# Decays in two items with the bias on GpSimd, the last three tiles of the output projection by column quarters, the residual of the result on GpSimd

## The chip, the cores and the metric

The kernel runs on 8 cores of one Trainium2 chip, all with the same program and each with its own part of the data. A core has five engines that run beside each other and wait for each other by semaphores: TensorE (PE, matmuls and transposes into the eight PSUM banks), VectorE (DVE), ScalarE (ACT), GpSimd (POOL, which also issues the loads of weights) and SyncE (SP, which issues the other transfers). Each engine works through its own instructions strictly in the order in which they were written. Time is device microseconds of the slowest core.

## What is computed

One layer of a hybrid decoder, for a prompt of 4 x 2048 tokens (each core has 1024 of them, and the 1024 before them for the state) and 128 running sequences with one new token each (16 for each core). The part that the change touches, cut from the reference:

```python
g = -exp(a_log) * softplus(a_in + dt_bias);  beta = sigmoid(b_in)
gc = cumsum(g, axis=-1)                               # in chunks
decay = exp(where(tril, gc[..., :, None] - gc[..., None, :], -inf))
lmat = where(strict, einsum('bhncd,bhnsd->bhncs', k * beta, k) * decay, 0)
sol = triangular_solve(lmat + I, rhs)                 # rhs from v, k, beta
intra = where(tril, einsum('bhncd,bhnsd->bhncs', q, k) * decay, 0)
...                                                   # state from chunk to chunk, gated norm -> o_a; pooling -> o_b
mix = concatenate([o_a, o_b]) @ w_out
x = x + rmsnorm(mix, norm_post_mix)
hm = rmsnorm(x, norm_pre_mlp)
ff = square(relu(hm @ w_up)) @ w_down
y = x + rmsnorm(ff, norm_post_mlp)
```

## The kernel before

**Delta rule.** A chunk is 128 tokens of four heads. There are 32 chunks (items n = 0 to 31): 16 over the tokens before the core's own, where only the state is wanted, and 16 main ones. Two lanes (n even and odd) work beside the input projection. For a chunk the items are, in this order: gK (product of keys, times the masked decay, giving A; GpSimd makes Y = I - A), gI, and six levels of gW (TensorE, copied by ScalarE, L1765) and gZ (TensorE, then VectorE's Y = 2Y - Z, L1477), by which the triangular system is inverted. After the third level gk (decayed keys and queries on GpSimd), gD and gQ are put in, and gf, the decay of chunk n + 2 of the same lane. Then gX, gy, gS, go, gB, gR, gF carry the state on and give the output.

Item gf: SP loads the cumulated decays of the chunk, broadcast over the partitions (L2013), into Ep; ScalarE takes the exponential Eb (L1713); GpSimd adds the mask, a large negative number outside the triangle (L1925); ScalarE takes four exponentials of 128 columns, one for each head with that head's bias (L1719), into DTB; in main chunks GpSimd makes DTBs by the strict mask (L1930). DTB or DTBs go into gK, DTB into gQ, Eb into gk. The whole of gf stands at one place of each engine's order.

**The order of the items** is made before the kernel is built by a planner (`Order`): it merges the lanes, the chain and the projection, with a table of assumed times for each item (`STEP`) and a list of what each item needs (`needs`). Every engine follows the one list that it gives. After it come the stages below, whose order is written out by hand.

**Output projection** (`tables`, list `out`; TensorE L918, the sample tile L915). Tile p is one of nine of the core's tokens: 0 to 6, then the 16 sample tokens (p = 7), then tile 7 (p = 8). Each has four column quarters n4 of 512, each 16 matmuls into one bank. Tiles 0 and 1 go together, quarter by quarter; then each tile with its four quarters. The weights of the first quarters lie in the buffers `wbuf`; the loads of the up projection's weights (GpSimd, L1882) take these buffers when their last quarter has been read, three units ahead. ScalarE copies each bank to `ffr` (three buffers, L1830) and after the fourth quarter takes the mean square (`square_in`, L1799 to L1803). VectorE scales and adds the residual (`post`, L1256 and L1258), SP stores the tile to `y_mid` and loads the next residual, ScalarE takes the second mean square (`square_mid`, L1816 to L1820), VectorE scales to bf16 (`scale_mid`, L1520), TensorE transposes (`norm_mid`, L1130, two tiles later) and VectorE copies to the transposed input `hT2` (`hT_mid`, L1529). The sample tile is in four parts that TensorE adds (`combine`, L897) and VectorE copies back (`merge`, L1268).

**MLP.** Eight groups of up projection (`feat`, L864; ScalarE's relu L1807, VectorE's square L1503) and down projection (`tok`, L877; VectorE adds the banks to `ffa`, L1572). In the first group the blocks go by tokens: four feature blocks for tokens 0 to 346, which need the transposed tiles 0 to 5 (6 tiles), four for the next 347, and from the ninth on all tiles are needed. The first two weight loads serve the first twelve blocks. ScalarE's relus stand behind the last `square_mid`.

**Result.** In the last group the down projection goes tile by tile, order 8, 0, 1 to 7. After the additions of tile t, VectorE runs `final` for tile t - 1 (sample tile after tile 1): it waits for the residual's load, scales and adds it by `post`. The list FIN (0, 8, 1, ..., 7) numbers these k = 0 to 8. SP's list is: load k, then store k - 1 behind its residual, so that load k stands behind the store of k - 2, with four buffers `xf`.

## Time and profile before

| | us |
|---|---|
| median of 3 runs | 2197.86 (2194.06 to 2199.7) |
| profiled execution | 2194.49 |
| its span on the slowest core (7) | 2192.7 |
| spans of the other cores | 2166.8 to 2189.4 |
| busy TensorE / VectorE / ScalarE / GpSimd | 1818.6 / 1084.4 / 819.6 / 279.5 |

The profile is of one execution on the slowest core. Times in its rows are us from the span's start unless ns stands there. An arrow names what ended the idle time ahead of an instruction. The stages are: projection and delta rule to about 1060 us, output projection to 1202, MLP to about 2110, result to the end. TensorE's share is high in the MLP and lower ahead of it.

### The profile page before, as it was taken

The page shows a single profiled execution, that of the slowest core. Times are in us where ns is not written, and L with a number is a line of the kernel's source. Part 1 is how long each engine was busy: PE and PEld are TensorE (multiplying, and loading weights), DVE is VectorE, ACT ScalarE, POOL GpSimd, SP SyncE. Part 2 cuts the span into 40 slices and gives each one's busy share as a digit, 9 for nine tenths or more (in the row PEclk, how much of TensorE's full clock was granted, in tenths as well). Part 3 has the DMA queues.
Part 4 walks back from the last instruction along what each step waited for, and adds up shares of the span by engine and source line. Part 5 has one row for each costly group of instructions (what it writes and reads, how often), then busy time and mean ns, then how long its engine had stood idle before and what let it go on. Part 6 is the DMA issues. An engine that isn't in the chain of part 4 may idle for free.

```text
span 2192.7 us, 37042 instructions; the slowest of 8 cores (2166.8 to 2192.7 us)
## 1 busy us (share of the span) xinstructions
PE 1818.6 (83%) x12592; PEld 1098.6 (50%) x12592; DVE 1084.4 (49%) x1864; ACT 819.6 (37%) x1759; POOL 279.5 (13%) x265
## 2 busy tenths in 40 slices
PE   3667857786878778876798699999999999999895
PEld 2445535554655456554343455555464646464552
DVE  4667867674577534554155234333334242423258
ACT  3757857765787654423344100101010101010122
POOL 1011211112332222212000000000000000000100
PEclk9889979997999888976799899999999999999998
DMA  9233461343333416226455677768685767676947
GB/s 202 39 72 49 83 140 37 44 60 49 49 49 49 68 24 113 63 63 98 111 165 118 107 112 90 141 68 134 74 128 73 120 88 111 90 101 103 131 87 267
DMA packets 237851, 206.86 MB, mean 94 GB/s; under 512 B 7251, under 2 KB 222547, under 8 KB 231141
## 3 DMA queue, kind: packets, MB, share of 16 engines
q0 software_dynamic: 168544, 105.45, 39.4%
q1 hardware_dynamic: 69128, 99.05, 15.4%
q8 instruction: 109, 1.79, 0.3%
q14 instruction: 70, 0.57, 0.1%
HBM read 283.49 MB, written 27.75 MB: 142 GB/s over the span
## 4 chain that ended last, share of the span: by engine, by line
PE 60%; ACT 11%; DVE 10%; issue 9%; DMA 7%; POOL 2%; ACTq 0%; DVEq 0%; SPq 0%; POOLq 0%
PE pb L864 19%; PE pb L877 18%; PE pb L835 9%; PE pb L918 4%; DMA wbuf<-w_up 3%; DMA arena<-xall 2%; DVE arena L1187 2%; POOL arena L1925 1%; DVE arena L1477 1%; PE pb L1065 1%; ACT arena L1765 1%; ACT arena L1719 1%; ACT arena L1676 1%; PE pb L1061 1%; ACT arena L1616 1%
## 5 line engine op out<-in xcount | busy, mean ns | idle before, releaser
L835 PE MATMUL pb<-hT,wbuf 128*128 128x388 bf16 (+6 forms) x2688 | 497.0, 331 | 17.3 <-DVE arena L1187 11.8
L864 PE MATMUL pb<-arena,wbuf 128*128 128x347 bf16 (+1 forms) x3072 | 461.0, 314 | 26.4 <-DMA wbuf<-w_up 24.2
L877 PE MATMUL pb<-wbuf,arena 128*128 128x512 bf16 x1920 | 420.5, 379 | 9.6 <-DVE arena L1503 9.6
L864 PEld LDWEIGHTS pb<-arena,wbuf 128*128 128x128 bf16 x3072 | 301.6, 98 | 185.6 <-issue 30.3
L1807 ACT ACTIVATE arena<-pb 128x347 bf16<-128x347 f32 (+1 forms) x192 | 88.4, 460 | 804.5 <-PE pb L864 804.5
L835 PEld LDWEIGHTS pb<-hT,wbuf 128*128 128x128 bf16 x2688 | 264.8, 103 | 150.2 <-issue 50.1
L877 PEld LDWEIGHTS pb<-wbuf,arena 128*128 128x128 bf16 x1920 | 185.6, 98 | 240.8 <-issue 20.8
L1503 DVE TENSOR_TENSOR arena<-arena 128x347 bf16<-128x347 bf16 (+1 forms) x192 | 65.3, 342 | 348.3 <-ACT arena L1807 347.9
L1187 DVE SCALAR_TENSOR_TENSOR arena<-pb,pvec_sb,arena 128x384 f32<-128x384 f32 (+1 forms) x360 | 202.8, 568 | 19.1 <-ACT arena L1594 9.6
L1477 DVE SCALAR_TENSOR_TENSOR arena<-arena,pb 128x512 bf16<-128x512 bf16 x192 | 129.8, 682 | 109.9 <-PE pb L1065 109.5
L1572 DVE TENSOR_TENSOR arena<-arena,pb 128x512 f32<-128x512 f32 x140 | 92.7, 686 | 99.7 <-PE pb L877 99.7
L1765 ACT ACTIVATE arena<-pb 128x512 bf16<-128x512 f32 x192 | 111.7, 587 | 57.1 <-PE pb L1061 56.8
L1572 DVE TENSOR_TENSOR hT<-hT,pb 128x512 f32<-128x512 f32 x112 | 76.5, 687 | 104.1 <-PE pb L877 104.1
L1065 PE MATMUL pb<-arena 128*128 128x128 bf16 x768 | 80.2, 232 | 49.9 <-ACT arena L1765 49.1
L1882 POOL DMA_DIRECT2D wbuf<-w_up x32 | 36.6, 1143 | 550.9 <-PE pb L889 268.6
L1061 PE MATMUL pb<-arena 128*128 128x128 bf16 x768 | 79.4, 231 | 25.9 <-DVE arena L1477 18.0
L1065 PEld LDWEIGHTS pb<-arena 128*128 128x128 bf16 x768 | 56.9, 104 | 72.6 <-issue 65.2
L1061 PEld LDWEIGHTS pb<-arena 128*128 128x128 bf16 x768 | 57.1, 104 | 48.8 <-issue 40.2
L1594 ACT ACTIVATE arena<-pb,pvec_sb 128x384 f32<-128x384 f32 (+1 forms) x120 | 65.0, 541 | 36.0 <-PE pb L835 33.8
L1864 POOL DMA_DIRECT2D wbuf<-w_down x30 | 26.2, 874 | 406.9 <-PE pb L864 301.7
L1950 POOL TENSOR_TENSOR arena<-identb,arena 128x512 bf16<-128x512 bf16 x32 | 38.0, 1188 | 280.0 <-DVE arena L1462 279.9
L1606 ACT ACTIVATE arena<-arena 128x384 f32<-128x384 f32 (+2 forms) x144 | 69.9, 486 | 8.6
(253 smaller groups left out, 2077.4 us busy)
## 6 DMA issues: line engine op xcount, KB each, us to landing
wbuf<-w_up POOLq DMA_DIRECT2D x32, 1024.0 KB, 15.0
wbuf<-w_down POOLq DMA_DIRECT2D x30, 1024.0 KB, 11.4
wbuf<-w_in POOLq DMA_DIRECT2D x28, 1024.0 KB, 11.5
arena<-xall SPq DMA_DIRECT2D x24, 1024.0 KB, 9.2
arena<-gcd SPq DMA_DIRECT2D x32, 256.0 KB, 4.3
arena<-st_gdn SPq DMA_DIRECT2D x16, 512.0 KB, 4.2
y_mid<-arena SPq DMA_DIRECT2D x8, 1024.0 KB, 4.7
arena<-st_gdn SPq DMA_DIRECT2D x32, 256.0 KB, 9.1
```

The costliest lines, as they stand in the source:

```text
L835: ins = e.matmul(out=pb[b["ph"]][:, 0:n], lhsT=wbuf[s["unit"] % NW][:, kc * 256 + s["j"] * 128:kc * 256 + (s["j"] + 1) * 128], rhs=hT[:, k ...
L864: ins = e.matmul(out=pb[b["ph"]][:, 0:s["n"]], lhsT=wbuf[s["unit"] % NW][:, kc * 256 + s["j"] * 128:kc * 256 + (s["j"] + 1) * 128], rhs=hT ...
L877: ins = e.matmul(out=pb[b["ph"]][0:r, 0:n], lhsT=src[:, kc, s["t"] * 128:s["t"] * 128 + r], rhs=w[:, kc * n:(kc + 1) * n], start=(kc == 0) ...
L918: ins = e.matmul(out=pb[b["ph"]][:, 0:512], lhsT=mixT[:, kc, s["t"] * 128:(s["t"] + 1) * 128], rhs=w, start=(kc == 0), stop=(kc == 15))
L1061: heads(lambda h, s: e.matmul(out=o[:, s], lhsT=Yt[n % 4][:, s], rhs=IL[l][:, s], start=True, stop=True)).then_inc(gp[l], 1)
L1065: heads(lambda h, s: e.matmul(out=o[:, s], lhsT=Wb[l][:, s], rhs=Yt[n % 4][:, s], start=True, stop=True)).then_inc(gp[l], 1)
L1187: e.scalar_tensor_tensor(out=a, in0=ps[:, 1 + jj:1 + jj + s["n"]], scalar=cw, in1=a, op0=ALU.mult, op1=ALU.add).then_inc(p_tp, 1)
L1477: e.scalar_tensor_tensor(out=Yt[n % 4], in0=Yt[n % 4], scalar=2.0, in1=pb[it[2]][:, :], op0=ALU.mult, op1=ALU.subtract).then_inc(gd[l], 1)
L1572: e.tensor_tensor(out=dv, in0=dv, in1=pb[BANKS[s["bank"]]["ph"]][:, 0:512], op=ALU.add).then_inc(f_dn, 1)
L1606: e.activation(out=r, in_=r, func=AF.Exp, scale=-1.0).then_inc(p_si[v % 2], 1)
L1765: e.activation(out=Wb[l], in_=ps, func=AF.Copy).then_inc(ga[l], 1)
L1807: e.activation(out=upT[s["G"] % 2][:, s["fc"], s["c0"]:s["c0"] + s["n"]], in_=pb[BANKS[s["bank"]]["ph"]][:, 0:s["n"]], func=AF.Relu).then_ ...
```

## The change

**Decays.** gf keeps the load, the first exponential and the mask, and GpSimd then adds the bias of all four heads in a second addition, the bias broadcast over the columns. A new item gh, put in after the fifth of the six levels, holds one exponential over 512 columns and, in main chunks, the strict mask. The planner's table and needs follow.

**Output projection.** The last three tiles (6, the sample tile, 7) go together, quarter by quarter. Their normalisation starts when all twelve banks have been copied, one tile behind the other. The transposes of tiles 4 and 5 stand behind the second and third quarter of the three, those of tile 6 behind the first four feature blocks, those of the last two behind the first eight.

**Result.** For the first seven in FIN, VectorE only scales and GpSimd adds the residual; VectorE no longer waits for the residual's load there. The last two stay on VectorE. SP's stores wait for GpSimd's addition.

```diff
@@ the planner's lists and items
-FO_A = ["Em"]
-FO_B = ["Em", "DTBs"]
+FO_A = ["Em", "Eb"]
+FO_B = ["Em", "Eb", "DTBs"]
+            if l == 5 and n + 2 < 32:
+                n2.append(("gh", n + 2))
-            gf=(0, "A", 0.6, "P", 1.25, "A", 1.6, "P", 1.25), ...
+            gf=(0, "A", 0.6, "P", 2.5), gh=(0, "A", 0.65, "P", 1.25), ...
+        elif k == "gh":
+            r = [("gf", n)]
-            r = [blk("k", "pn4"), ("gf", n)] + ...
+            r = [blk("k", "pn4"), ("gh", n)] + ...
-    it += [("gf", 0), ("gf", 1)]
+    it += [("gf", 0), ("gf", 1), ("gh", 0), ("gh", 1)]
-    for p, n4 in [(p, n4) for n4 in range(4) for p in H2] + [(p, n4) for p in range(2, 9) for n4 in range(4)]:
+    for p, n4 in [(p, n4) for ps in ((0, 1), (2,), (3,), (4,), (5,), (6, 7, 8)) for n4 in range(4) for p in ps]:
@@ TensorE
-                if s["n4"] == 3 and s["p"] >= 2:
+                if s["n4"] == 3 and 2 <= s["p"] < 6:
                     norm_mid(s["p"] - 2)
+                if s["p"] == 8 and s["n4"] in (1, 2):
+                    norm_mid(3 + s["n4"])
...
             for s in UP[0:4]:
                 feat(s)
-            norm_mid(7)
+            norm_mid(6)
             for s in UP[4:8]:
                 feat(s)
+            norm_mid(7)
             norm_mid(8)
@@ VectorE, final and the loop over the tiles
+                if k < NPF:
+                    r = rows_of(i)
+                    e.wait_ge(z_ss, 10 + k)
+                    e.scalar_tensor_tensor(out=ffa[i][0:r, :], in0=ffa[i][0:r, :], scalar=zst[0:r, (9 + k) % 2:(9 + k) % 2 + 1], in1=nrm[0:r, :], op0=ALU.mult,
+                                           op1=ALU.mult).then_inc(z_st, 1)
+                    return
...
-                if p >= 1:
+                if p >= 1 and p != 6:
                     scale_mid(p - 1)
-                if p >= 2:
+                if p == 5:
+                    hT_mid(3)
+                    scale_mid(5)
+                    hT_mid(4)
+                    hT_mid(5)
+                elif 2 <= p < 5:
                     hT_mid(p - 2)
...
-            hT_mid(7)
-            hT_mid(8)
+            for p in (6, 7, 8):
+                hT_mid(p)
@@ ScalarE
-                    e.wait_ge(fo[l], FO_(n, "Em"))
-                    e.wait_ge(ab_dv, 14 if part else 5)
+                elif k == "gh":
+                    n = it[1]
+                    part, g, c, l = where(n)
+                    e.wait_ge(fo[l], FO_(n, "Eb"))
                     if n >= 2:
                         e.wait_ge(gd[l], V_(n - 2, "intra", "A"))
-                    for h in range(4):
-                        ins = e.activation(out=DTB[l][:, h * 128:(h + 1) * 128], in_=Ep[l][:, h * 128:(h + 1) * 128], func=AF.Exp,
-                                           bias=bia[part][:, ws(n) + h:ws(n) + h + 1])
-                    ins.then_inc(fa[l], 1)
+                    e.activation(out=DTB[l], in_=Ep[l], func=AF.Exp).then_inc(fa[l], 1)
...
+                if p == 8 and s["n4"] == 0:
+                    square_mid(5)
...
+            for p in (6, 7, 8):
+                if MID[p] == 8:
+                    e.wait_ge(z_cb, 4)
+                e.wait_ge(n_tr, 2 * (p - 1))
+                square_in(MID[p], p, ffr[p % 3], xbm[p % 2])
+                if p > 6:
+                    square_mid(p - 1)
             square_mid(8)
@@ GpSimd
+                    e.wait_ge(fo[l], FO_(n, "Em"))
+                    e.wait_ge(ab_dv, 14 if part else 5)
+                    e.tensor_tensor(out=h4(Ep[l]), in0=h4(Ep[l]), in1=bch(bia[part][:, ws(n):ws(n) + 4]), op=ALU.add).then_inc(fo[l], 1)
+                elif k == "gh":
...
+            for k in range(NPF):
+                i = FIN[k]
+                r = rows_of(i)
+                e.wait_ge(z_st, 10 + k)
+                e.wait_ge(z_x[k % 4], 16 * ((5 if k % 4 == 0 else 4) * (k % 4 < 2) + k // 4 + 1))
+                e.tensor_tensor(out=ffa[i][0:r, :], in0=ffa[i][0:r, :], in1=xf[k % 4][0:r, :], op=ALU.add).then_inc(z_pl, 1)
@@ SP, the loads and stores of the result
                     if k >= 4:
-                        e.wait_ge(z_dv, 9 + k - 3)
+                        e.wait_ge(z_pl, k - 3)
...
-                    e.wait_ge(z_dv, 9 + k)
+                    if k <= NPF:
+                        e.wait_ge(z_pl, k)
+                    else:
+                        e.wait_ge(z_dv, 9 + k - NPF)
```

## Rows read from the trace of the kernel before

**Rows 1.** Head of the profile's page: span of the slowest core.
```profile
span 2192.7 us, 37042 instructions; the slowest of 8 cores (2166.8 to 2192.7 us)
```

**Rows 2.** Busy us (instructions) of PE, PEld, DVE, ACT, POOL in the delta-rule stage.
```profile
100.00:1060.00 960.00, 707.02 (x6002) 495.52 (x6000) 586.82 (x1127) 591.74 (x1324) 206.52 (x177) 0.88 0.39 66
```

**Rows 3.** Waits of TensorE: line, releaser, us in total, times, longest.
```profile
PE pb L1065 <- ACT arena L1765: 49.1, 43, 8.3
PE pb L1039 <- DVE arena L1477: 35.0, 23, 4.8
...
PE pb L1130 <- DVE arena L1529: 6.7, 1, 6.7
```

**Rows 4.** Chain of waits from 100 to 1060 us, by line.
```profile
by line: PE pb L835 19.7%; issue 15.9%; DVE arena L1187 4.2%; POOL arena L1925 3.2%; DVE arena L1477 3.2%; PE pb L1065 3.0%; ACT arena L1765 3.0%; ACT arena L1719 2.8%; PE pb L1061 2.6%; DVE arena L1230 2.5%; ACT arena L1616 2.4%; PE pb L10
```

**Rows 5.** Timeline of one decay: start, us, engine, line, [idle before <- releaser].
```profile
603.08 0.63 ACT L1713 ACTIVATE arena<-arena 128x512 bf16<-128x512 f32 x1 [0.93 <-POOL arena L1943]
605.21 1.28 ACT L1719 ACTIVATE arena<-arena,bia 128x128 bf16<-128x128 f32 x4 [1.50 <-POOL arena L1925]
...
607.22 0.38 PE L1065 MATMUL pb<-arena 128*128 128x128 bf16 x4 [1.41 <-ACT arena L1765]
```

**Rows 6.** The mask addition by its line: count, min/median/max ns, first and last start.
```profile
L1925 POOL TENSOR_TENSOR arena<-arena,negs x16: 1150/1154/1690, 119.4 to 480.9; 128x512 f32<-128x512 f32 x16
```

**Rows 7.** Timeline of TensorE and GpSimd's loads around the up projection's start.
```profile
1192.14 2.28 POOL L1882 DMA_DIRECT2D wbuf<-w_up  x2 [134.15 <-PE pb L918]
...
1200.06 1.89 PE L918 MATMUL pb<-arena 128*128 128x512 bf16 x8
...
1215.39 6.73 PE L864 MATMUL pb<-arena,wbuf 128*128 128x347 bf16 x32 [12.55 <-DMA wbuf<-w_up]
1227.98 7.25 PE L864 MATMUL pb<-arena,wbuf 128*128 128x347 bf16 x32 [5.86 <-DMA wbuf<-w_up]
...
1248.37 0.90 PE L864 MATMUL pb<-arena,wbuf 128*128 128x346 bf16 x5 [2.16 <-DVE arena L1529]
```

**Rows 8.** Timeline of the last tile's normalisation on ScalarE and VectorE.
```profile
1203.05 1.91 ACT L1799 ACTIVATE arena<-arena 128x2048 bf16<-128x2048 f32 x1 [0.41 <-PE pb L1130]
...
1205.84 2.35 DVE L1256 SCALAR_TENSOR_TENSOR arena<-arena,zst 128x2048 f32<-128x2048 f32 x1 [5.63 <-ACT zst L1803]
...
1208.29 2.29 DVE L1258 TENSOR_TENSOR arena<-arena 128x2048 f32<-128x2048 f32 x1
1210.50 1.27 DVE L1520 TENSOR_SCALAR arena<-arena,zst 16x2048 bf16<-16x2048 f32 x1
...
1211.70 2.33 DVE L1529 TENSOR_TENSOR arena<-pb,pvec_sb 128x1024 bf16<-128x1024 bf16 x2
```

**Rows 9.** TensorE of core 1: end of the projection and ninth feature block.
```profile
1194.72 1.24 PE L918 MATMUL pb<-arena 128*128 128x512 bf16 x5
...
1229.28 0.89 PE L864 MATMUL pb<-arena,wbuf 128*128 128x346 bf16 x5 [2.16 <-DVE arena L1529]
```

**Rows 10.** Timeline of the result: one load, the last matmuls, VectorE behind them.
```profile
2133.11 0.43 SPq L2074 DMA_DIRECT2D arena<-y_mid  x1
...
2166.14 3.62 PE L877 MATMUL pb<-wbuf,arena 128*128 128x512 bf16 x16
...
2175.97 2.48 DVE L1572 TENSOR_TENSOR arena<-arena,pb 128x512 f32<-128x512 f32 x4
...
2183.46 2.35 DVE L1256 SCALAR_TENSOR_TENSOR arena<-arena,zst 128x2048 f32<-128x2048 f32 x1 [0.36 <-DMA arena<-y_mid]
```

**Rows 11.** Loads of the middle result: us from issue to landing.
```profile
DMA to landing us min/median/max: 6.7/8.3/9.8
```

**Rows 12.** VectorE's product L1203 by line; one of them beside a GpSimd product.
```profile
L1203 DVE TENSOR_TENSOR arena<-arena x48: 414/548/1474, 59.7 to 651.3; 128x384 f32<-128x384 f32 x32, 128x256 f32<-128x256 f32 x16
...
607.80 1.15 POOL L1938 TENSOR_TENSOR arena<-arena 128x512 bf16<-128x512 bf16 x1
...
608.39 0.98 DVE L1203 TENSOR_TENSOR arena<-arena 128x384 f32<-128x384 f32 x1
```

More of the change, by code:

```diff
@@ L269 @@
             pn0=(0, "A", 0.5), pn1=(0.3,), pn2=(0, "A", 0.53), pn3=(0, "A", 0.5), pn4=(0, "V", 0.55), pp=(0.4, "A", 0.6),
-            gf=(0, "A", 0.6, "P", 1.25, "A", 1.6, "P", 1.25), gK=(0.32, "V", 0.7, "P", 1.2), gI=(0.65, "A", 0.6), gW=(0.32, "A", 0.6), gZ=(0.32, "V", 0.7),
+            gf=(0, "A", 0.6, "P", 2.5), gh=(0, "A", 0.65, "P", 1.25), gK=(0.32, "V", 0.7, "P", 1.2), gI=(0.65, "A", 0.6), gW=(0.32, "A", 0.6), gZ=(0.32, "V", 0.7),
             gk=(0, "P", 2.4), gD=(0.32, "V", 0.7), gQ=(0.32, "V", 0.7), gX=(0.65, "A", 0.6), gy=(0.32, "A", 0.6), gS=(0.32, "V", 1.4), go=(0.65, "A", 1.2),
@@ L358, in needs @@
             r = [("ab3", p)] + ([("gQ" if n >= 18 else "gD", n - 2), ("gk", n - 2)] if n >= 2 else [])
+        elif k == "gh":
+            r = [("gf", n)]
         elif k == "gK":
-            r = [blk("k", "pn4"), ("gf", n)] + ([("gZ", n - 2, 5)] if n >= 2 else []) + ([("gB", n - 3)] if n >= 3 else [])
+            r = [blk("k", "pn4"), ("gh", n)] + ([("gZ", n - 2, 5)] if n >= 2 else []) + ([("gB", n - 3)] if n >= 3 else [])
             if n >= 19:
@@ L759, in build_program @@
         z_cb = sem("z_cb")
+        z_pl = sem("z_pl")
         w_l = [sem("w_l%d" % i) for i in range(3)]
@@ L765, in build_program @@
         FIN = [0, 8, 1, 2, 3, 4, 5, 6, 7]
+        NPF = 7
         UNIT_AT = [24 * G + x for G in range(8) for x in ((17, 23) if G == 0 else (2, 5, 8, 11, 17, 23) if G == 1 else (5, 11, 17, 23))]
@@ L1025, in _ @@
                     ins.then_inc(s_p, 1)
-                elif k[0] == "g" and k not in ("gf", "gk", "gB", "gF"):
+                elif k[0] == "g" and k not in ("gf", "gh", "gk", "gB", "gF"):
                     n = it[1]
@@ L1139, in _ @@
                         e.wait_ge(t_dv, 8)
-                if s["n4"] == 3 and s["p"] >= 2:
+                if s["n4"] == 3 and 2 <= s["p"] < 6:
                     norm_mid(s["p"] - 2)
+                if s["p"] == 8 and s["n4"] in (1, 2):
+                    norm_mid(3 + s["n4"])
                 if s["t"] == 8 and s["n4"] == 3:
-                    e.wait_ge(o_ev, 4 * s["p"] + 4)
+                    e.wait_ge(o_ev, s["i"] + 1)
                     for c in COMB[0:4]:
@@ L1447, in _ @@
                     e.tensor_copy(out=kep[:, 1, :, :], in_=smp[:, 8:16, :]).then_inc(s_v, 1)
-                elif k[0] == "g" and k not in ("gf", "gk", "gB"):
+                elif k[0] == "g" and k not in ("gf", "gh", "gk", "gB"):
                     n = it[1]
@@ L1832, in _ @@
                     e.wait_ge(o_ev, s["i"] + 1)
-                    if s["t"] == 8:
-                        e.wait_ge(z_cb, 4)
-                    if p >= 2:
-                        e.wait_ge(n_tr, 2 * (p - 1))
-                    square_in(s["t"], p, ffr[p % 3], xbm[p % 2])
-                    if p:
-                        square_mid(p - 1)
+                    if p < 6:
+                        if p >= 2:
+                            e.wait_ge(n_tr, 2 * (p - 1))
+                        square_in(s["t"], p, ffr[p % 3], xbm[p % 2])
+                        if p:
+                            square_mid(p - 1)
+            for p in (6, 7, 8):
+                if MID[p] == 8:
+                    e.wait_ge(z_cb, 4)
+                e.wait_ge(n_tr, 2 * (p - 1))
+                square_in(MID[p], p, ffr[p % 3], xbm[p % 2])
+                if p > 6:
+                    square_mid(p - 1)
             square_mid(8)
@@ L1925, in _ @@
                     e.tensor_tensor(out=h4(Ep[l]), in0=h4(Ep[l]), in1=bc4((negi if part else negs)[:]), op=ALU.add).then_inc(fo[l], 1)
+                    e.wait_ge(fo[l], FO_(n, "Em"))
+                    e.wait_ge(ab_dv, 14 if part else 5)
+                    e.tensor_tensor(out=h4(Ep[l]), in0=h4(Ep[l]), in1=bch(bia[part][:, ws(n):ws(n) + 4]), op=ALU.add).then_inc(fo[l], 1)
+                elif k == "gh":
+                    n = it[1]
+                    part, g, c, l = where(n)
                     if part:
```

## The prediction, made before the changed kernel was timed

> **What bounds the kernel now.** I read the head of the profile first [rows 1]: the time is that of the slowest core, 2192.7 us, and the fastest core needs 26 us less for the same program. The profiled execution took 2194.49 us, 1.8 more than its span and 3.4 less than the median of the runs. Then I read the busy times by stretch [rows 2]. In the delta-rule stage (100 to 1060 us) TensorE is busy 707 of 960 us, VectorE and ScalarE about 590 each and GpSimd 207: no engine is full, so what counts are the waits in TensorE's fixed order. The waits of TensorE [rows 3] show 49.1 us on ScalarE's copies of W and 35.0 us on VectorE's update of Y; the single 6.7 us is in the output projection. The chain of waits for the same stretch [rows 4] runs through the mask addition of the decays (L1925) for 3.2% and through their exponentials (L1719) for 2.8%, that is 31 and 27 us of 960. Last I read the timeline at the three places that change.
>
> **Decays.** ScalarE takes a decay in one piece today. After the exponential E of 0.63 us it stands still for 1.50 us until GpSimd has added the mask, then runs four exponentials of 128 columns in 1.28 us; only then come the copies queued behind it, and TensorE's wait of 1.41 us on such a copy follows [rows 5]. The program has 32 chunks. Twelve of TensorE's waits on the copies of W stand right behind such a piece, 20.5 us together; the one at 607 us is typical.
>
> The change puts E in the item gf and the masked exponential in gh, after the first five of the six levels. For each chunk it removes the wait of 1.50 and the four exponentials (1.28) and adds one exponential over 512 columns, which has the shape of E: 0.63, or about 0.5 of queue time. ScalarE gets back 1.50 + 1.28 - 0.50 = 2.28 us a chunk, 73 us in all. GpSimd gets one more addition, 32 x 1.154 = 37 us by the mask addition of the same shape [rows 6], lying beside idle time, since it is busy 22% of this stretch. Behind that addition on GpSimd wait the strictly masked decay, Y's first value and the gate product, each 1.15 us later; TensorE's waits on GpSimd were too short to be listed. SP's load of the next row of cumulated decays waits for the masked exponential as before, one chunk ahead. Bounds for what the time gains: nothing, if VectorE is next everywhere; 31 + 27 = 58 us, if all of the chain's two pieces go and nothing takes their place. I take the value near the twelve direct waits. With 2.28 us back each of them (1.7 on average) can vanish, but the next step of each level is VectorE's update of Y, on which TensorE already waits 35 us; I give a third back: 13 us. The list of items is rearranged by the planner with the new costs, which can cost or give some 8 us; that widens the range only.
>
> **Output projection.** Two waits of TensorE are at stake. One is the 6.7 us before the transposes of tile 5, because the short sample tile leaves VectorE no time [rows 3]. In the new order these transposes stand behind the second and third quarter of the last three tiles, with some 7 us of matmuls between them, and I count the wait as gone: the projection ends at 1201.95 - 6.65 = 1195.3 instead of 1201.95 [rows 7].
>
> The other is the first weights of the up projection. Two loads are issued at 1192.14, when the last tile has read its first quarter, with three banks to come that end 9.8 us later, so 3.3 each; TensorE has them at 1215.39 after a wait of 12.55 and at 1227.98 after 5.86 [rows 7], 23 and 36 us after issue. By quarters, the buffers come free with nine banks to come, six of them full: at least 20 us before 1195.3, by 1175. With the same 36 us both are there by 1211, and before the transposes that follow them can start (below). These waits of 18.4 us go.
>
> What is late next is the normalisation. The three tiles' squares, scales and residuals now begin only when ScalarE has copied the last of twelve banks, and follow one another through two engines. From that copy (1195.3 + 0.7 = 1196.0) with [rows 8]: square and the two small activations 2.7 (from 1203.05 until the scale at 1205.84), scale and residual 4.75, the four copies of the sample tile 2.6 (like four additions from the banks, 2.48 in [rows 10]), its square 2.8 and its 4.75, the scaling to bf16 1.35: 19, at 1215. Then the transposes of the first tile, about 2, the last tile's square 2.8 and 4.75, and its second square 2.9: 31.5 us. Then ScalarE takes the four relus that it has put off, which frees the bank for the seventh feature block; two blocks after a wait took 6.73 [rows 7], making 38.7; the transposes of the last two tiles, about 2, and the two copies to the transposed input (2.33) 4.3 more: 43.0. The ninth block starts at 1196.0 + 43 = 1239 instead of 1248.4, a gain of 9.4 on core 7. On core 1 the weights are early: its ninth block comes at 1229.28, only 33.3 us after the projection's end at 1195.96 [rows 9], and there the new order loses 43.7 - 33.3 - 6.65 = 3.8 us. But core 1 is 19 us ahead of core 7 at this block, and does not set the time. A core that waits a little less than core 7 may become the slowest; I take 8 us. Bounds: 3 us, if the store of tile 5 meets the early weight loads and holds the eviction of the third bank longer; 12, if the idle TensorE costs nothing.
>
> **Result.** VectorE falls behind TensorE at the end: the last matmul ends at 2166.14 + 3.62 = 2169.8, the last addition from the banks at 2178.5, and two more scales and residuals follow [rows 10]. Per tile it needs 2.48 + 2.35 + 2.29 = 7.1 us; with the residual on GpSimd 4.8. So VectorE would be 8 us earlier with the last additions. But the end hangs on SP too. SP issues load k only behind the store of tile k-2, in program order, and a load takes 6.7 to 9.8 us, median 8.3 [rows 11]. An addition of 2048 columns on GpSimd is not in the trace; by the 512-column row it is 4 x 1.154 = 4.6 us, between 2.29 (VectorE's) and 4 x 1.69 = 6.8. I take 4.6, from the same operation and type. Then two tiles cost 8.3 + 0.4 + 4.6 = 13.3 us in SP's loop, under TensorE's two tiles, but it starts late: the first residual ends 2.3 us later than VectorE's did, so the third tile's load leaves at 2133.11 + 2.3 = 2135.4, the ninth's three rounds later at 2175.3, and it lands at 2183.6. Today VectorE has it at 2183.46. The last two operations, 4.75 us, stay on VectorE and the end is where it was, 0.1 later. I put this edit at 1 us lost, bounds 6 gained (loads of 6.8) and 6 lost (loads of 9.8).
>
> VectorE and GpSimd do not run quite freely beside each other: a product of VectorE that takes 0.55 us in the median, and up to 1.47, took 0.98 at 608.39, where a GpSimd product had 0.56 us to go [rows 12]. The Trainium skill (SBUF - State Buffer, "Who interferes with whom") says that a VectorE instruction with two SBUF inputs and a GpSimd instruction that reads SBUF exclude each other, and the later one waits for all of the earlier. By the row a meeting costs 0.4 us; by the rule a scale of the result can wait for the rest of an addition of 4.6 us.
>
> **Sum.** 2194.5 - 13 - 8 + 1 = 2174.5 us for the profiled execution; the median of the runs was 3.4 above it: 2178 us.
>
> **Rivals.** *The freed ScalarE time is not needed*: TensorE then waits for VectorE instead, as the 35.0 us of [rows 3] suggest; the twelve direct waits speak against it. 2197.9 - 8 + 1 = 2191.
>
> *The chain gives more*: the mask addition leaves ScalarE's path altogether, 31 us by [rows 4]; the many short waits on VectorE speak against it. 2197.9 - 31 - 8 + 1 = 2160.
>
> *VectorE and GpSimd exclude each other*: in the result each scale meets an addition and waits for it, or the other way, so that SP's loop loses 2.35 on the first round and part of it later, 4 us instead of 1, and 3 of the 13 us are lost where 37 us of new additions meet products in the decays. 2184. It is the skill's rule above, for which the product at 608.39 speaks.
>
> *Slower: the masked decay comes too late.* gh stands one level before the end; in the sixteen main chunks the exponential (0.63), GpSimd's strict mask (1.15) and two handovers (0.5) make 2.3 us, which one level of W and Z just covers. If GpSimd has the other lane's two products before it (2.3 us), VectorE's first operation of the chunk waits that long, with everything behind it in VectorE's queue, copies of the convolution included. 16 x 2.3 = 37 us against the 20 gained: 2178 + 37 = 2215. It turns the sign from 20 / 16 = 1.25 us per chunk. GpSimd's 22% speaks against it.
>
> **How the numbers follow.** Forecast 0.45, alone 2168 to 2188; freed time unused 0.2; more from the chain 0.15; exclusion 0.1; late decays 0.1. A difference under 0.3% (6.6 us) can't be told from none. Faster: nearly all of the forecast, half of the unused case, all of the chain and most of the exclusion: 0.77. Same 0.15, slower 0.08. The range of 2160 to 2196 leaves out the late decays and half of the chain's case.
>
> **What would show it.** In the new trace ScalarE's waits of 1.50 us on the mask addition are gone and TensorE's 49.1 us on the copies of W have shrunk to about 30; the first weights of the up projection are issued over 20 us before the projection ends and TensorE does not wait for them, but has two gaps of 5 to 10 us before and between the fifth to eighth feature blocks; the last loads of the middle result land as late as now and VectorE waits for them. The prediction is wrong if the delta-rule stage is no shorter, if the ninth feature block starts more than 44 us after the projection, or if the end moves by over 6 us against the last matmul.

## The result: 52 us faster, where 20 were predicted

The kernel before took 2198.8 us in the runs beside it, the changed one 2147.0 (2146.3 to 2147.0). The ratio is 0.977, with an interval of 0.975 to 0.979, and the forecast of 2178 and its range are missed on the fast side. Ratios here leave out executions in which the cores of one die show a lower granted clock than the other. The head of the profile after, the busy times from 100 us to the start of its output projection, and TensorE's waits in the same stretch (line, releaser, us in total, times, longest), all of the slowest core:

```profile
span 2145.5 us, 37010 instructions; the slowest of 8 cores (2116.7 to 2145.5 us)
```

```profile
100.00:1016.50 916.50, 698.68 (x5990) 492.17 (x5988) 590.06 (x1123) 569.60 (x1223) 240.94 (x209) 0.87 0.41 68
```

```profile
PE pb L1071 <- ACT arena L1785: 22.9, 27, 5.1
PE pb L1067 <- DVE arena L1492: 22.2, 27, 2.1
PE pb L1045 <- DVE arena L1492: 21.6, 20, 2.3
```

The span is 47.2 us shorter than in [rows 1], and nearly all of that is gained before the output projection: on the slowest core it starts at 1016.5 us instead of 1061.0, and in the median over the eight cores at 1010.8 instead of 1060.0. On the slowest core the kernel before needed 707 us of TensorE in the 961 us from 100 us up to there [rows 2]; now it needs 699 in 916.5. So its idle time fell by 36 us and its busy time by 8, at nearly the same granted clock (0.88 and 0.87). The 49.1 us of waits on the copies of W became 22.9, the 35.0 us on the update of Y became 21.6 [rows 3]; the second line above, also a wait on the update of Y, stood at 18.0 before. GpSimd's busy time grew by the 32 additions of the bias (240.9 against 206.5).

ScalarE's waits on GpSimd's additions, before the change and after it (same columns):

```profile
ACT arena L1719 <- POOL arena L1925: 49.6, 32, 2.0
```

```profile
ACT arena L1741 <- POOL arena L1956: 2.9, 2, 1.7
```

The timeline of one decay after (start, us, engine, line), which answers to [rows 5]:

```profile
590.40 0.62 ACT L1734 ACTIVATE arena<-arena 128x512 bf16<-128x512 f32 x1
591.03 1.09 ACT L1785 ACTIVATE arena<-pb 128x512 bf16<-128x512 f32 x2
591.16 1.31 POOL L1953 TENSOR_TENSOR arena<-arena,negi 128x512 f32<-128x512 f32 x1
592.68 1.04 POOL L1956 TENSOR_TENSOR arena<-arena,bia 128x512 f32<-128x512 f32 x1 [0.20 <-POOL arena L1953]
...
603.40 0.62 ACT L1741 ACTIVATE arena<-arena 128x512 bf16<-128x512 f32 x1
```

The chain of waits from 100 to 1017 us, by line, which answers to [rows 4]:

```profile
by line: PE pb L841 22.1%; issue 15.0%; DMA wbuf<-w_in 4.6%; DVE arena L1196 4.2%; DVE arena L1492 4.0%; PE pb L1071 3.3%; PE pb L1067 3.3%; DVE arena L1239 2.6%; PE pb L1015 2.3%; ACT arena L1785 1.8%; DMA arena<-w_pool 1.8%; ACT arena L16
```

The mask addition (now L1953) and the decays' exponentials (L1741), 6% of the chain before, are no longer among the lines shown, the smallest of which has 1.8%. In the timeline, right behind the first exponential ScalarE runs two copies of W, where it stood still before. GpSimd adds mask and bias beside them, and the masked exponential follows 10 us later without a wait.

The middle stage, TensorE and GpSimd's loads of the first weights, which answers to [rows 7]:

```profile
1121.10 2.30 POOL L1910 DMA_DIRECT2D wbuf<-w_up  x2 [107.56 <-PE pb L924]
...
1148.97 1.89 PE L924 MATMUL pb<-arena 128*128 128x512 bf16 x8
...
1160.09 9.77 PE L870 MATMUL pb<-arena,wbuf 128*128 128x347 bf16 x48 [6.86 <-DVE arena L1283]
...
1183.40 7.70 PE L870 MATMUL pb<-arena,wbuf 128*128 128x347 bf16 x32 [6.65 <-ACT arena L1827]
...
1195.15 5.07 PE L870 MATMUL pb<-arena,wbuf 128*128 128x346 bf16 x22 [2.16 <-DVE arena L1544]
...
2029.12 30.00 PE L870 MATMUL pb<-arena,wbuf 128*128 128x347 bf16 x192 [10.49 <-DMA wbuf<-w_up]
```

The first weights are issued 29.8 us before the projection ends (1150.86), and nothing waits for them. The ninth block starts 44.3 us after that end. The last line is longer than before: late in the up projection this core waits 10.5 us for weights, where the slowest core before waited 5.8.

The end, VectorE and GpSimd, which answers to [rows 10]:

```profile
2083.44 6.43 POOL L2012 TENSOR_TENSOR hT<-hT,arena 128x2048 f32<-128x2048 f32 x1 [37.06 <-DVE hT L1274]
...
2087.80 4.23 DVE L1274 SCALAR_TENSOR_TENSOR hT<-hT,zst,arena 128x2048 f32<-128x2048 f32 x1
...
2124.26 4.50 POOL L2012 TENSOR_TENSOR arena<-arena 128x2048 f32<-128x2048 f32 x1 [1.36 <-DMA arena<-y_mid]
...
2130.44 2.35 DVE L1265 SCALAR_TENSOR_TENSOR arena<-arena,zst 128x2048 f32<-128x2048 f32 x1 [8.03 <-DMA arena<-y_mid]
```

VectorE is early now, but it waits 8.0 us for a load of the middle result. From the start of TensorE's last matmul to the end of VectorE's last addition the median over the cores is 21.2 us, and was 18.4; this stretch is meant below by the stretch behind the last matmul.

### The profile page after: what moved, and what is told of

Read it like the earlier page. It is cut to its first block, busy times and chain, and to the rows that moved or that the text cites. A ratio compares the mean times of both kernels' runs of the same rounds, so it can differ in the third digit from the quotient of the medians.

```text
span 2145.5 us, 37010 instructions; the slowest of 8 cores (2116.7 to 2145.5 us)
## 1 busy us (share of the span) xinstructions
PE 1812.8 (84%) x12592; PEld 1095.5 (51%) x12592; DVE 1080.3 (50%) x1857; ACT 798.9 (37%) x1663; POOL 353.0 (16%) x304
## 4 chain that ended last, share of the span: by engine, by line
PE 63%; DVE 10%; DMA 9%; issue 8%; ACT 7%; POOL 2%; DVEq 0%; ACTq 0%; POOLq 0%; SPq 0%
PE pb L870 19%; PE pb L883 19%; PE pb L841 10%; PE pb L924 5%; DMA arena<-xall 2%; DMA wbuf<-w_in 2%; DVE arena L1196 2%; DVE arena L1492 2%; DMA wbuf<-w_up 2%; PE pb L1071 1%; PE pb L1067 1%; DMA arena<-y_mid 1%; ACT arena L1697 1%; DVE arena L1239 1%; PE pb L1015 1%
## 5 line engine op out<-in xcount | busy, mean ns | idle before, releaser
L870 PE MATMUL pb<-arena,wbuf 128*128 128x347 bf16 (+1 forms) x3072 | 463.8, 315 | 26.2 <-DMA wbuf<-w_up 10.5
L1071 PE MATMUL pb<-arena 128*128 128x128 bf16 x768 | 80.4, 233 | 23.4 <-ACT arena L1785 22.9
L1067 PEld LDWEIGHTS pb<-arena 128*128 128x128 bf16 x768 | 56.4, 104 | 52.6 <-issue 44.2
```

Of the source, the lines that this page charges most:

```text
L870: ins = e.matmul(out=pb[b["ph"]][:, 0:s["n"]], lhsT=wbuf[s["unit"] % NW][:, kc * 256 + s["j"] * 128:kc * 256 + (s["j"] + 1) * 128], rhs=hT ...
L1067: heads(lambda h, s: e.matmul(out=o[:, s], lhsT=Yt[n % 4][:, s], rhs=IL[l][:, s], start=True, stop=True)).then_inc(gp[l], 1)
L1071: heads(lambda h, s: e.matmul(out=o[:, s], lhsT=Wb[l][:, s], rhs=Yt[n % 4][:, s], start=True, stop=True)).then_inc(gp[l], 1)
```

## Experiments: which part gives the time

Each run is the kernel before, or the one named, with one edit. Starts of the projection are medians over eight cores.

**The decays alone** (items gf and gh, the planner's new costs; nothing else of the change).

> Only the decays are changed (two items, bias on GpSimd, one exponential, the planner's new costs and needs); output projection and result as before. The whole change took 52 us off. Its trace puts some 45 us of that ahead of the output projection. If the decays alone are the source, this run is 40 to 48 us under the kernel before (2150 to 2160) and the output projection starts at 1013 us on core 7, where it started at 1061. If the three edits help each other, it is under 30 us faster.

Measured: 0.9769 (0.9725 to 0.9813), 51 us, a little more than expected; the projection starts at 1011.1, and on core 7 at 1020.4, later than expected for it. The decays alone carry all of the gain that can be told: what the two other parts add to 0.9769 (the change has 0.9767) is lost in the interval.

**The other two parts alone**: the last three tiles by quarters, and the residual on GpSimd.

> Kernel before with one part of the change: the last three tiles of the output projection by column quarters (and the order of norms, squares and relus that belongs to it), decays and result as before. The prediction's term: -8 us on the cores that wait for the first weights of the up projection (its bounds -3 to -12), that is 2187 to 2196, with 2190 likeliest. The trace should show the projection shorter by the 6.65 us stall, no wait on the two first weights, and the ninth feature block 44 us after the projection's end on every core. Rival: the weights' waits were a loss only on cores that were late for other reasons; cores whose ninth block came 30 to 34 us after the projection's end lose 3 to 8 us by the new order, and if one of them becomes the slowest the time is the same as before (2195 to 2201).

> Kernel before with one part of the change: the residual of the result's first seven tiles on GpSimd, all else as before. The prediction's term: +1 us (bounds -6 to +6), since the end hangs on SP's loads, which stand in its queue behind the stores: 2199 to 2201, the time from TensorE's last matmul to the end of the core within 2 us of the 17 to 20 us of before. Rival: VectorE is what the end hangs on and GpSimd frees it: -5 us or more, 2194 or less. Second rival: VectorE's scales and GpSimd's additions get in each other's way, and the tail grows by 4 us or more: 2203 or above.

Measured: 0.9998 (0.9981 to 1.0014) and 1.0010 (0.9979 to 1.0040). The residual leaves the time the same within its interval, as forecast; the stretch behind the last matmul is 21.1 us in the median (18.4 before), 2.7 longer where at most 2 were expected. The quarters do all that was worked out for them, projection 134.3 us instead of 141.1, no wait on the first weights, ninth block 44.2 us behind it, and gain nothing. That is the time of the rival in the expectation; whether its reason holds, the next section shows. Both edits are those parts of the diff shown ahead, put into the kernel before. TensorE's longest late gap on core 1 in the run of the quarters, and the us from issue to landing of the two last w_up loads there:

```profile
2077.88 30.80 PE L864 MATMUL pb<-arena,wbuf 128*128 128x347 bf16 x192 [11.87 <-DMA wbuf<-w_up]
```

```profile
DMA to landing us min/median/max: 36.0/36.9/37.7
```

On core 3 of the kernel before, whose projection started latest, the same two loads took:

```profile
DMA to landing us min/median/max: 23.3/23.8/24.2
```

On the other late cores of that kernel (0, 4 and 7) they took 25 to 32 us, on the late cores of the run of the quarters 32 to 38.

In the run of the quarters cores 1, 2, 5 and 7 start the projection 7 to 8 us behind their neighbours 0, 3, 4 and 6, and wait 9.1 to 11.9 us here; the neighbours wait 0 to 2.4. In the kernel before, the late core of each pair started the projection 5 to 9 us behind and stood 17 to 23 us behind at the ninth block, after its longer waits for the first weights; late in the up projection it waited 0 to 5.8.

## Experiments: where the gain of the quarters went

**The order of the last loads.** GpSimd issues the two last w_down loads behind the last w_up but one:

```
-                if i == NU - 2:
+                if i == NU - 1:
                     e.wait_ge(mm, DOWN[7 * 36 - 1]["bank"] + 1)
                     w_down_in(7, 2, wlast[2], w_l[0])
                     w_down_in(7, 3, wlast[3], w_l[0])
                 w_load(i)
```

> The run of the last three tiles by quarters alone (2198 us, no gain) with one edit: in GpSimd's queue the two last loads of w_down, which are needed last, are issued behind the last load but one of w_up instead of ahead of it. Theory 'given back': the late core of each pair gains 7 to 9 us at the projection and the first weights and loses 9 to 12 us waiting for that load (35 to 38 us from issue to landing, against 24 to 32 before); with two loads less ahead of it it lands in 15 to 28 us, the wait goes, and the prediction's term appears: 2187 to 2191. If the neighbour core's loads alone make it late, half stays: 2192 to 2195. Rival 'nothing gained in the middle': 2196 to 2200.

Measured: 1.0001 (0.9982 to 1.0020). The time is that of the rival, but the wait did not go. The load in question lands in 26 us on core 1, but the next one takes 38.6, and TensorE waits for that:

```profile
2090.99 16.80 PE L864 MATMUL pb<-arena,wbuf 128*128 128x347 bf16 x96 [11.04 <-DMA wbuf<-w_up]
```

The order only chose which load is late. The next two runs change the amount of data.

**Less data.** Of the two last w_down loads only the first quarter is fetched; the other three quarters of these weights are left out, and TensorE multiplies what stands in their place, with the same instructions. Once on the kernel with the quarters, once on the kernel before:

```
-                    w_down_in(7, 2, wlast[2], w_l[0])
-                    w_down_in(7, 3, wlast[3], w_l[0])
+                    for n4 in (2, 3):
+                        e.dma_start(out=wlast[n4][:, 0:1024].rearrange("p (k n) -> p k n", k=2),
+                                    in_=w_down.ap()[7 * 1024:7 * 1024 + 256, n4 * 512:(n4 + 1) * 512].rearrange("(k p) n -> p k n", p=128)).then_inc(w_l[0], 16)
```

> The run of the last three tiles by quarters alone (2198 us), with less traffic at the end: of each of the two last 1 MB loads of w_down only the first quarter is fetched, and the other three quarters of these weights are left out of the computation (old values stand there). TensorE's and all other work is the same. Theory 'given back' (the late core of each pair reaches its last loads only some 7 us behind its neighbour, and 4 MB a core are then too much for the time left): the wait of 9 to 12 us goes and the time falls to 2187 to 2191. Rival 'nothing gained in the middle': 2195 to 2200.

> The control: the kernel before with the same three quarters of two loads left out. Its late cores stand 16 to 25 us behind their neighbours and wait 0 to 6 us for their last loads. 'Given back': 2193 to 2198, so that the run of the quarters with light loads is 5 to 9 us faster than this one, the term of the prediction. Rival: both fall alike, to within 3 us of each other.

Measured: 0.9928 (0.9905 to 0.9951) with the quarters, 0.9981 (0.9954 to 1.0007) without. No core waits for late weights any more. The two last w_up loads on core 1 in the run with the quarters:

```profile
DMA to landing us min/median/max: 12.6/14.6/16.6
```

Between these two runs the quarters are worth 0.0053 of 2199, 12 us, though their intervals lie only just apart. So the gain of the middle stage is real, and in the run of the quarters the late cores give it back at their last loads; without 1.5 MB of these it stays. For the whole change this was not run by itself; its slowest core has the 10.5 us of waiting shown ahead. The Trainium skill (HBM Reference, "Specifications (TRN2)") says that the two cores of a pair share their memory's bandwidth. The late waits, of 9 to 12 us on one core of each pair, agree with it; that the sharing of memory makes them, rather than another limit of the loads, was not shown by itself.

## Experiments: why the decays give so much

**Place, form and list.** The change does two things to a decay: the masked exponential stands later in ScalarE's queue (release), and it is one instruction instead of four, with the bias on GpSimd (form). It also gives the planner other costs, so the whole list of items is another. These runs separate the three:

> The new kernel's list of items (the planner's new costs and needs), but the decay in the old form, in one piece at the place of gf: ScalarE waits for the mask and takes four biased exponentials, GpSimd adds no bias; gh is empty. Other stages as before. Theory R (ScalarE's queue is released): the wait is back, so nothing is gained, 0 to 10 us slower than before (2198 to 2208). Theory L (the rearranged list): the gain stays, 30 to 45 us faster (2154 to 2168).

> The old list with gh put in as in split_old, but the masked exponential stays four instructions of 128 columns with the bias on ScalarE, and GpSimd adds no bias: only the wait of 1.50 us per chunk is taken off ScalarE, its 1.28 us of work stays. Theory R: the wait is 1.50 of the 2.28 us per chunk, so about two thirds of split_old's gain. If the number of instructions counts rather than the wait: under a third of it. Theory L: 0 to 8 us faster than before.

> The kernel before's list of items, untouched, with gh put into it just ahead of the last level's gW; the decay in the new form (two items, bias on GpSimd, one exponential). TensorE and VectorE keep their old order. Other stages as before. Theory R: 30 to 45 us faster than before (2154 to 2168). Theory L: no more than the 13 us of the prediction (2185 to 2198).

> The decays alone, with the same list of items as the run of the decays alone (2147 us, ratio 0.973 to 0.981), but the masked item keeps its four biased exponentials on ScalarE and GpSimd adds no bias: only the place of the masked item differs from before. Theory 'release' (the 1.50 us for which ScalarE's queue stood behind GpSimd is all that matters): the time stays at 2140 to 2153. Rival 'less work' (three exponentials less, 0.8 us a chunk or 25 us in all, carry what the new list gains over the old one): 2160 to 2172.

> The other half: the decays alone in the new list, with one exponential and the bias on GpSimd, but the masked item stands directly behind the first one on all engines, so that ScalarE's queue now stands behind two additions of GpSimd (about 2.65 us) instead of one (1.50). Theory 'release': no gain at all, 2207 as with the new list and the old decays, or up to 32 x (1.15 - 0.78) = 12 us more: 2205 to 2222. Rival 'less work': 2165 to 2190, as ScalarE runs three exponentials less a chunk.

The edits, cut to the lines that matter: on the old list the item gh is put in where the new code has it (first block); "in place" moves each gh directly behind its gf (second); "four" keeps the biased exponentials in gh and leaves the bias addition out of gf (third). The fourth row of the table has the new list with the old code of gf.

```
+    for x in seq:
+        if x[0] == "gW" and x[4] == 5 and x[1] + 2 < 32:
+            it.append(("gh", x[1] + 2))
+        it.append(x)
...
```

```
+    for x in [y for y in seq if y[0] != "gh"]:
+        it.append(x)
+        if x[0] == "gf":
+            it.append(("gh", x[1]))
```

```
-                    e.activation(out=DTB[l], in_=Ep[l], func=AF.Exp).then_inc(fa[l], 1)
+                    for h in range(4):
+                        ins = e.activation(out=DTB[l][:, h * 128:(h + 1) * 128], in_=Ep[l][:, h * 128:(h + 1) * 128], func=AF.Exp,
+                                           bias=bia[part][:, ws(n) + h:ws(n) + h + 1])
+                    ins.then_inc(fa[l], 1)
```

| list | masked item | form | ratio (interval) | projection starts |
|---|---|---|---|---|
| old | in place | four (kernel before) | 1 | 1060.0 |
| old | later | four | 0.9859 (0.9831 to 0.9887) | 1029.1 |
| old | later | one, bias on GpSimd | 0.9861 (0.9822 to 0.9900) | 1024.2 |
| new | in place | four | 1.0027 (0.9988 to 1.0066) | 1060.5 |
| new | in place | one, bias on GpSimd | 1.0146 (1.0118 to 1.0174) | 1088.0 |
| new | later | four | 0.9805 (0.9779 to 0.9830) | 1009.4 |
| new | later | one, bias on GpSimd | 0.9769 (0.9725 to 0.9813) | 1011.1 |

Read down the table: with the item in place the new list gains nothing; with one exponential in place the time even rises by 32 us (26 against the row above), because ScalarE now stands behind two additions. Its waits on GpSimd in that run, and in the run of the row above:

```profile
ACT arena L1729 <- POOL arena L1936: 89.3, 32, 3.5
```

```profile
ACT arena L1723 <- POOL arena L1929: 50.8, 32, 2.0
```

89.3 us of standing still instead of 50.8, and three exponentials less a chunk do not make up for it. Release alone gives 31 us on the old list and 49 between the two rows with four exponentials on the new one. The form gives nothing in the time on the old list (its projection starts 4.9 us earlier), where a third of the gain was expected from it; on the new one the two ratios differ by 8 us with overlapping intervals and the starts by 1.7 the other way, so nothing is shown there. On the old list the released kernel's waits (slowest core) show what release does, and what the list does beyond it:

```profile
PE pb L1046 <- DVE arena L1484: 35.5, 23, 4.2
PE pb L1072 <- ACT arena L1775: 31.9, 32, 9.5
```

Release took 17 us out of the waits on W (49.1 before) and put nothing onto those on Y (35.0 before). The new list then takes both to about 22.

All waits of TensorE from 100 us to the projection's start, added up by the engine that ended them (medians over the cores), say how the two work together. Before, they are 83 us on ScalarE and 155 on VectorE. Release on the old list (four exponentials) makes them 60 and 155: it takes 24 us of waits on ScalarE away, behind the copies of W and behind others, and none comes back on VectorE. The new list in place, with the old decay, has 110 and 128: 27 us of waits on VectorE go, but as many come back on ScalarE, so nothing is gained. New list and release together have 65 and 131. What is left of each gain is TensorE's busy time (709 us before, 701 and 694 in the two released runs), for which no run here shows a cause.

**How much room the item has.** Decays alone, gh one level earlier, in the planner's list for that place.

```
-            if l == 5 and n + 2 < 32:
+            if l == 4 and n + 2 < 32:
```

> The decays alone (2147 us), with the masked item one level earlier (before the fifth of the six levels instead of before the last), in the planner's list for that place. Between the two items there is then one level less for GpSimd's two additions of 2.3 us. If the masked decay was close to too late before the last level (the prediction's slower rival), earlier is better: 2140 or less. If GpSimd's two additions now end behind the point where ScalarE reaches the masked item, part of the block comes back: 2155 to 2175. If both places have room, only the list differs: 2140 to 2153.

Measured: 0.9835 (0.9792 to 0.9878); projection at 1023.4, 12 us later than with gh before the sixth level. That is a time expected for a block that comes back, but the block is not back:

```profile
ACT arena L1724 <- POOL arena L1931: 4.3, 4, 1.7
```

4.3 us of waits against 2.9. So both places have room, and what differs, by some 15 us with intervals that overlap, is most likely the list made for each place: TensorE waits 147 us on VectorE here and 131 with gh before the sixth level, and 57 and 64 on ScalarE. Place and list were not changed one without the other, and why one list fits better was not followed further.

## Experiments: a faster version

**SP's order in the result.** The changed kernel, cut here to the added lines, with the first four residual loads issued together and each store followed by the load of three tiles on:

```
+            for k in range(4):
+                i = FIN[k]
+                r = rows_of(i)
+                e.dma_start(out=xf[k % 4][0:r, :], in_=y_mid.ap()[i * 128:i * 128 + r, :]).then_inc(z_x[k % 4], 16)
...
                     e.dma_start(out=y_main.ap()[i * 128:i * 128 + r, :], in_=ffa[i][0:r, :]).then_inc(z_y, 16)
+                if k + 3 < 9:
+                    i = FIN[k + 3]
+                    r = rows_of(i)
+                    e.dma_start(out=xf[(k + 3) % 4][0:r, :], in_=y_mid.ap()[i * 128:i * 128 + r, :]).then_inc(z_x[(k + 3) % 4], 16)
```

> The changed kernel (2147 us) with one edit on SP: the first four residual loads of the result are issued together, and then each store is followed at once by the load of the tile three further on, so that no load stands in the queue behind a store it has nothing to do with and no load waits on the addition of a later tile. If SP's order is what keeps the result's edit from paying (the prediction's reason for +1), the tail from the last matmul to the end of the core goes from 19.5 to 24 us down to 12 to 16, and the time falls by 6 to 9 us to 2138 to 2141. If the mutual slowing of VectorE and GpSimd is what costs, loads come earlier but the tail stays within 2 us and the time at 2145 to 2148.

Measured: 0.9758 (0.9720 to 0.9797). The stretch behind the last matmul is 16.4 us on every core, 4.8 less than the 21.2 of the change, which confirms SP's order as what kept the residual from paying; the expected 12 to 16 was missed by little. In the whole time the 4.8 us cannot be told apart from none. What is left there is seen in VectorE and GpSimd:

```profile
2120.27 4.51 POOL L2012 TENSOR_TENSOR arena<-arena 128x2048 f32<-128x2048 f32 x1 [2.36 <-DVE arena L1274]
2122.38 4.55 DVE L1265 SCALAR_TENSOR_TENSOR arena<-arena,zst 128x2048 f32<-128x2048 f32 x1
```

The scale starts 2.40 us before the addition's end (2124.78) and takes 4.55 instead of 2.35.

**Relus earlier.** Besides, ScalarE takes four relus ahead of the last tile's square, and VectorE copies the transposed input ahead of the squares of the feature blocks (only ScalarE's part is shown).

```
+            for s in UP[0:4]:
+                relu(s)
             square_mid(8)
-            for s in UP[0:8]:
+            for s in UP[4:8]:
                 relu(s)
```

> The kernel with SP's order of loads, and besides the first four relus of the up projection are taken by ScalarE before the last tile's square instead of behind all of it, and VectorE copies the transposed input of the last tiles ahead of the squares of the feature blocks. If, as the prediction's sum for the middle stage has it, the serial chain of normalisations and the relus behind it set the ninth feature block, it comes at 36 to 39 us after the projection's end instead of 44, and the time falls by 5 us against the run before it in this list. If the ninth block waits only on the last tile's scaling, the relu order does nothing and the time is within 2 us of that run.

Measured: 0.9713 (0.9688 to 0.9738), median 2135.9; the ninth block comes 37.1 us behind the projection on every core, as expected. This is the fastest version run, 0.5% below the change. TensorE in the middle stage on its slowest core (5), where the 6.65 us gap on the relus is 1.31:

```profile
1178.04 4.91 PE L870 MATMUL pb<-arena,wbuf 128*128 128x347 bf16 x32 [1.31 <-ACT arena L1827]
```

**The exchange of loads on top.**

> The fastest kernel so far (2136 us: the change, SP's loads and stores in turn, relus earlier) with the same exchange of loads. Its cores wait 0 to 5 us for that load. 'Given back': these waits go, on cores that do not all set the time: 2130 to 2135. If the exchange makes the last loads of w_down late instead, TensorE waits for them before the result and the time rises to 2138 or more.

Measured: 0.9743 (0.9717 to 0.9769). No gain, and TensorE still waits 1 to 11 us for the last w_up loads; it agrees with the run of the exchange on the quarters. The time is the one expected for late w_down loads, but TensorE waits for none of these at the end.

## Why the prediction was wrong, step by step

**The decays are the step that failed: 13 us forecast, 51 measured.** What was counted was nearly right: the 1.50 us waits went, three exponentials a chunk went, GpSimd's new additions (1.04 us each) lie beside idle time, and the masked exponential is not late. The one that is left takes 0.62 us rather than the 0.50 of the sum, so that ScalarE gets back 2.16 us a chunk, not 2.28. What was wrong is how the time was sized from this. First, only the twelve waits that stand directly behind a decay were counted, and a third of them given back to VectorE. On the old list release alone shortened the waits on ScalarE by 24 us, which is near the 20.5 counted, and left those on VectorE at 155: nothing was to be given back. It shortened the time by 31, as some 8 us of TensorE's busy time went too, which the sum did not hold and whose cause stays open. The queue's 32 x 1.50 = 48 us were worth 31 us there. Second, the planner's list was allowed 8 us to either side. It is worth nothing that can be told from noise, at most a loss, while the hold is there, and 12 to 20 us more once it is gone: it takes 27 us of waits off VectorE in both cases, but the hold turns them into waits on ScalarE. Adding the two up as separate terms could not give this. The upper bound of 58 us, from the chain of waits [rows 4], holds the result; the choice within the bounds was bad, and the range cut the chain's case in half.

**The output projection: 8 us forecast, nothing measured, and the missed step stands behind the place where the prediction stopped.** Up to the ninth block each number is close: projection 134.6 us in the median (134.3 worked out, 141.0 less 6.65), first weights 29.8 us ahead, gaps of 6.86 and 6.65 us, ninth block 44.3 us behind (43.7). Then the sum took 8 us as gained for good. In the run of the quarters the late core of each pair uses its gain to come nearer to its neighbour, and the last loads take 9 to 12 us back.

**The result: 1 us lost forecast, 2 measured** (the residual alone, interval -5 to +9), so the size cannot be told from none. On the slowest core of the change, loads land in 5.9 to 8.3 us and VectorE waits 9.1 us for the last two; SP's order is the reason, shown by the run that changes it.

**The rivals.** "Freed time is not needed" falls with the table. "The chain gives more" was the nearest, and its price of 31 us is what release gives on the old list, which is partly luck: it is the chain's share of one line, and the new list is not in it. "The masked decay comes too late" falls: next to no block (2.9 us), and one level earlier is not faster. "VectorE and GpSimd exclude each other" is right as a mechanism and cost nothing that can be told in the whole time. In the fence of the end, an addition that runs until 2089.87 holds the scale that starts at 2087.80: it ends at 2092.03, 2.16 after the addition, so nearly all of its usual 2.35 us come behind the other's end. The Trainium skill (SBUF - State Buffer, "Who interferes with whom") has the later of the two wait for all of the earlier, and this trace agrees to 0.2 us. The run of SP's order has a meeting that goes further: a scale that starts at 2091.07 on its slowest core takes 8.35 us and ends at 2099.42, behind a running addition and behind the next one too, which starts only at 2092.76 and ends at 2097.27.

**Of the signs that were named:** ScalarE's waits gone, yes; W waits at about 30, yes on the old list (31.9), 22.9 with the new one; weights early and two gaps, yes; loads as late as now with VectorE waiting, yes. None of them would have shown the late weights. One sign of being wrong was met, by 0.3 us: the ninth block comes 44.3 us behind the projection, where more than 44 was named. The two others were not: the delta-rule stage is shorter, and the end moved by 2.8 us.

## To carry to other kernels

When an in-order queue that feeds a serial chain is held, size the hold by its share in the chain of waits (31 us here for the addition that held, 58 with the exponentials) or by its whole length (48), and give nothing of it back to the next engine without a row that shows it: here it was worth 31 us on the old list and 49 on one fitted again around it, against the 13 of the sum. Follow a gain on the slowest core to the end of the program: ask which transfer it will meet earlier, and whether the neighbour core's transfers stand there. Move a wait to the end of a queue's other work before making its instructions cheaper: here the cheaper form left in place lost 26 us against the dearer one in the same list.

## What the runs showed of the hardware

An addition of 2048 float columns took GpSimd 4.50 us alone and 6.4 to 6.6 when a scale of VectorE was running or waiting as it started. A scale of 2.35 us took up to 4.6 behind one such addition and 8.35 behind two. An addition of 512 columns took 1.04 with the bias, one value for each 128 columns, and 1.15 with the mask. The same two 1 MB loads took 12.6 to 38.6 us on core 1, by the loads around them.
